# Expert weights in packets of 32 KB, column halves in alternating groups, and a gather of its own for the first expert

**Trace summary.** One profiled execution on the slowest core, in us unless ns is written; L12 is line 12 of the kernel. 1 busy time (PEld: TensorE's weight loads), 2 busy tenths in 40 slices (PEclk: granted clock), 3 DMA queues, 4 the chain that ended last, 5 costly groups with the idle time before them and its releaser, 6 DMA issues.

```text
span 1295.9 us, 15431 instructions
## 1 busy us (share of the span) xinstructions
PE 1208.1 (93%) x6185; PEld 624.2 (48%) x6185; DVE 408.6 (32%) x816; ACT 246.8 (19%) x482; POOL 5.6 (0%) x25
## 2 busy tenths in 40 slices
PE   7999999999999999999889999999898989999896
PEld 5889877877943333333333333333333333333332
DVE  7742455546451123221112222111211222221113
ACT  6543445523430001000000000000000000000001
POOL 1000000000000000000000000000000000000000
PEclk9999899999999999999999999999999999999999
DMA  9735323133989999999999999999999999999994
GB/s 308 254 105 197 129 82 114 66 130 131 347 347 388 428 430 430 428 428 428 429 430 429 428 428 430 427 428 429 430 429 429 430 426 429 429 429 429 428 429 167
DMA packets 56779, 450.76 MB, mean 348 GB/s; under 512 B 11620, under 2 KB 12932, under 8 KB 32036
## 3 DMA queue, kind: packets, MB, share of 16 engines
q1 hardware_dynamic: 56372, 448.27, 83.8%
q10 hardware_dynamic: 336, 1.44, 0.4%
HBM read 448.64 MB, written 1.05 MB: 347 GB/s over the span
## 4 chain that ended last, share of the span: by engine, by line
PE 60%; DMA 36%; DVE 2%; issue 1%; ACT 1%; SPq 0%; DVEq 0%
DMA ring<-in_w_gate_up 32%; PE ps L1753 17%; PE ps L1797 10%; PE ps L1354 5%; PE ps L1356 4%; PE ps L1355 4%; PE ps L1703 3%; PE ps L1448 3%; PE ps L1712 3%; DMA extra<-in_w_gate_up 3%; DMA ring<-in_w_in 1%; PE ps L1579 1%; PE ps L1615 1%; PE ps L1779 1%; PE ps L1590 1%
## 5 line engine op out<-in xcount | busy, mean ns | idle before, releaser
L1242 DVE TENSOR_SCALAR early<-ps 128x512 f32<-128x512 f32 x32 | 22.1, 692 | 689.1 <-PE ps L1753 689.1
L1753 PE MATMUL ps<-ring,hT 128*64 128x512 f32 x752 | 173.2, 600 | 27.3 <-DMA ring<-in_w_gate_up 22.3
L1753 PE MATMUL ps<-ring,mT 128*64 128x512 f32 x768 | 175.3, 595 | 23.7 <-DMA ring<-in_w_gate_up 23.5
L1797 PE MATMUL ps<-ring,early 128*64 128x512 f32 x768 | 171.4, 595 | 0.0
L1753 PEld LDWEIGHTS ps<-ring,hT 128*64 128x64 f32 x752 | 57.3, 138 | 134.0 <-issue 132.6
L1753 PEld LDWEIGHTS ps<-ring,mT 128*64 128x64 f32 x768 | 58.2, 136 | 131.0 <-issue 129.4
L812 ACT ACTIVATE early<-early 128x512 f32<-128x512 f32 x32 | 20.2, 631 | 522.6 <-DVE early L1242 522.6
L1797 PEld LDWEIGHTS ps<-ring,early 128*64 128x64 f32 x768 | 53.0, 137 | 100.0 <-issue 100.0
L1354 PE MATMUL ps<-hT_high,ring_high 128*128 128x256 f32 x288 | 87.3, 303 | 1.3 <-PE ps L1356 0.9
L1224 DVE TENSOR_TENSOR xs<-ps,xs 128x1024 f32<-128x1024 f32 x66 | 80.4, 1220 | 15.7 <-PE ps L1712 14.0
L1355 PE MATMUL ps<-hT_low,ring_high 128*128 128x256 f32 x288 | 83.0, 288 | 0.0
(11 more groups left out here) (299 smaller groups left out, 1296.2 us busy)
## 6 DMA issues: line engine op xcount, KB each, us to landing
ring<-in_w_gate_up SPq DMA_DIRECT2D x95, 2048.0 KB, 32.3
ring<-in_w_down SPq DMA_DIRECT2D x48, 2048.0 KB, 34.6
extra<-in_w_gate_up SPq DMA_DIRECT2D x32, 2048.0 KB, 32.2
extra<-in_w_down SPq DMA_DIRECT2D x16, 2048.0 KB, 34.8
ring<-in_w_in SPq DMA_DIRECT2D x11, 2048.0 KB, 8.4
ring<-in_w_mem_kv SPq DMA_DIRECT2D x2, 2048.0 KB, 10.4
ring<-in_w_out SPq DMA_DIRECT2D x2, 2048.0 KB, 7.6
ring<-in_w_in SPq DMA_DIRECT2D x4, 512.0 KB, 7.1
```

Source lines behind the costliest of these rows:

```text
L1242: v.tensor_scalar(gm.rearrange("p (k n) -> p k n", k=2), gu[:, :, :, 0], LIMIT, None, ALU.min).then_inc(g_clamped, 1)
L1753: i = mm(ps[half, k, :], x_of[:, c, :], w, start=c == 0, stop=c == KC - 1)
L1797: i = mm(ps[half, 5, :], lhs, places[pos][:, 1024 * r + 512 * h:1024 * r + 512 * h + 512], start=s == 0 and r == 0, stop=s == 1 and r == 3)
```

**Old kernel.**

| | us |
|---|---|
| median of 3 runs | 1295.27 (1295.05 to 1298.9) |
| the profiled execution's own time | 1298.17 |
| its span | 1295.9 |
| TensorE busy in the span | 1208.1 (93%) |
| VectorE busy | 408.6 (32%) |
| ScalarE busy | 246.8 (19%) |
| DMA, mean over the span | 348 GB/s, 450.76 MB |

**Computes.**

```python
def moe_ffn(h, w_router, b_router, w_gate_up, b_gate_up, w_down, b_down):
    logits = (hf @ w_router + b_router).astype(jnp.float32)
    top_val, top_idx = lax.top_k(logits, TOP_K)          # 4 of 32
    gate = jax.nn.softmax(top_val, axis=-1)
    ...
    def expert_block(args):
        e, toks = args
        xt = h_pad[toks]
        gu = xt @ w_gate_up[e] + b_gate_up[e]            # 1024 -> 2048
        g = jnp.minimum(gu[:, 0::2], SWIGLU_LIMIT)
        u = jnp.clip(gu[:, 1::2], -SWIGLU_LIMIT, SWIGLU_LIMIT)
        act = (u + 1.0) * g * jax.nn.sigmoid(SWIGLU_ALPHA * g)
        return act @ w_down[e] + b_down[e]               # 1024 -> 1024
    ...
x = x + moe_ffn(rms_norm(x, g_ffn[l]), ...)
return rms_norm(x, g_final)
```

**Modification.**

- Gate/up weights: a block pair is one transfer of 4 MB, four consecutive rows (32 KB) on a partition. Down weights: the whole 4 MB matrix is one transfer, eight consecutive rows (32 KB) on a partition. The ring is four places of 4 MB. The first two experts' blocks and the down weights of every eighth expert still come in halves of 2 MB.
- The column halves no longer take the first and the last half of the columns, but alternating groups of eight floats (four gate/up pairs, so four units), so that the order of the activations fits the eight rows a partition.
- First expert: only its own 64 columns are selected and gathered before it starts; the other three experts' columns are gathered in its turn and the next one's. The products of the down bias go into the scatter of the first expert's output.
- The small loads (biases, final gain) are issued by SyncE; the rounding of the gate/up bias happens during the output projection. The prefix sums of the router use bfloat16.

```diff
+        quads = [quad_of(extra, 0), quad_of(ring, 4), quad_of(ring, 8), quad_of(ring, 0)]
+        def place_of(pos):
+            return quads[pos // 2][:, 4096 * (pos % 2):4096 * (pos % 2) + 4096]
...
-            def slot_load(j, s, e, first=False):
-                if s < KC // 2:
-                    src = w_gate_up[0, bass.ds(e, 1)].rearrange("a (s p k) n -> (a p) s (k n)", p=P, k=2)[:, s, :]
-                else:
-                    src = w_down[0, bass.ds(e, 1)].rearrange("a (s m k) n -> (a m) s (k n)", m=P, k=4)[:, s - KC // 2, :]
-                pos = (BLOCKS * j + s - (not (first and BLOCKS * j + s < 3))) % SLOTS
-                sp.dma_start(places[pos], src).then_inc(slot_full[pos], 16)
+            def rows_of_block(e, i):
+                if i < 2:
+                    return w_gate_up[0, bass.ds(e, 1)].rearrange("a (s p k) n -> (a p) s (k n)", p=P, k=4)[:, i, :]
+                return w_down[0, bass.ds(e, 1)].rearrange("a (m k) n -> (a m) (k n)", k=8)
+            def half_load(e, s, pos):
+                src = rows_of_block(e, s // 2)[:, 4096 * (s % 2):4096 * (s % 2) + 4096]
+                sp.dma_start(place_of(pos), src).then_inc(slot_full[pos], 16)
+            def whole_load(e, j, i):
+                quad = (3 * j + i) % 4
+                sp.dma_start(quads[quad], rows_of_block(e, i)).then_inc(slot_full[2 * quad], 16)
...
-                for s in range(skip, BLOCKS):
-                    sp.wait_ge(ring_used, BLOCKS * (NE * level + 2 * GE * q + j) + s - SLOTS + (0 if skip else 1))
-                    slot_load(j, s, 2 * GE * q + j)
-            item(0, 0, 1, 3)
+                n = NE * level + 2 * GE * q + j
+                for i in range(3):
+                    if in_halves(j, 2 * i):          # j == 7, down weights
+                        for s in (2 * i, 2 * i + 1):
+                            sp.wait_ge(ring_used, BLOCKS * n + s - SLOTS + 1 + later)
+                            half_load(2 * GE * q + j, s, 2 * ((3 * j + i) % 4) + s % 2)
+                    else:
+                        sp.wait_ge(ring_used, BLOCKS * n + 2 * i + 1 - SLOTS + 1 + later)
+                        whole_load(2 * GE * q + j, j, i)
+            for s in (3, 4, 5):
+                sp.wait_ge(ring_used, s - 2)
+                first_load(1, s)
+            item(0, 0, 2, 1)
...
+            def gather_own():
+                t.wait_ge(own_selected, 1)
+                for c in range(KC):
...
+                    for b in range(TB):
+                        i = mm(ps[:, 2 + c // 4, CAP * (c % 4):CAP * (c % 4) + CAP], xview[:, b, c // 4, c % 4, :],
+                               S[:, b, 0:CAP], start=b == 0, stop=b == TB - 1)
...
+            def every_other(w, h):
+                return w.rearrange("p (m h x) -> p m h x", h=2, x=8)[:, :, h, :]
...
-                            col = 2 * F * (c % 2) + F * h + 512 * k
-                            w = places[pos][:, col:col + 512] if whole else spare[2 * (c % 2) + h][:, 512 * k:512 * k + 512]
+                            col = 2 * F * (c % 2) + F * k
+                            if whole:
+                                w = every_other(place_in_turn(level, q, j, c // 2)[:, col:col + F], h)
+                            else:
+                                w = every_other(spare[2 * (c % 2) + k], h)
                             i = mm(ps[half, k, :], x_of[:, c, :], w, start=c == 0, stop=c == KC - 1)
...
-                    if first and c in (1, 3):
-                        gather(level, g, c // 2 + 2, 4 + c // 2)
...
+                if opening and j == 0:
+                    gather_rest(0)
+                    gather_rest(1)
...
-                bias_turn = first and isinstance(level, int)
-                if bias_turn:
-                    t.wait_ge(gT_ready, 1)
-                    t.wait_ge(bdown_in, 16)
-                    down_bias(0)
```

More of the change, by code:

```diff
@@ L217, in hybrid_layer @@
         i8 = reused(TB, 8).bitcast(U32)
-        idxf = reused(TB, 8)
         nm = reused(TB)
@@ L363, in hybrid_layer, with quad_of @@
         z = ps[0:HD, 0, 0:64].rearrange("p (k c) -> p k c", k=2)
[L366 to L370, removed]
+        def quad_of(m, s):
+            return m[:, s:s + 4, :].rearrange("p s n -> p (s n)")
+        quads = [quad_of(extra, 0), quad_of(ring, 4), quad_of(ring, 8), quad_of(ring, 0)]
@@ L372, in hybrid_layer, with one_of_first_two @@
+        def place_of(pos):
+            return quads[pos // 2][:, 4096 * (pos % 2):4096 * (pos % 2) + 4096]
         spare = [mT[:, :, :].rearrange("p c t -> p (c t)")[:, 0:1024], mT[:, :, :].rearrange("p c t -> p (c t)")[:, 1024:2048],
                  early[:, 0:1024], early[:, 2048:3072]]
+        FIRST_PLACE = {(0, 0): 0, (0, 1): 1, (0, 2): 2, (0, 4): 3, (0, 5): 4,
+                       (1, 0): 5, (1, 1): 6, (1, 2): 7, (1, 3): 0, (1, 4): 1, (1, 5): 2}
+        def one_of_first_two(level, q, j):
+            return isinstance(level, int) and isinstance(q, int) and level == q == 0 and j < 2
@@ L375, in in_spare, with in_halves @@
         def in_spare(level, q, j, s):
[L377 to L384, removed]
+            return one_of_first_two(level, q, j) and (j, s) == (0, 3)
+        def in_halves(j, s):
+            return j == 2 * GE - 1 and s >= KC // 2
@@ new lines, in arrival_of, with place_in_turn @@
+        def arrival_of(level, q, j, s):
+            if one_of_first_two(level, q, j):
+                pos = FIRST_PLACE[(j, s)]
+                return pos, 1 if BLOCKS * j + s < 9 else 2
+            quad = 3 * j + s // 2
+            pos = 2 * (quad % 4)
+            if s % 2 and in_halves(j, s):
+                return pos + 1, 2 + PAIRS * level + q
+            return pos, 6 * (PAIRS * level + q) + quad // 4 + 1
+        def place_in_turn(level, q, j, s):
+            if one_of_first_two(level, q, j):
+                return place_of(FIRST_PLACE[(j, s)])
+            return place_of(2 * ((3 * j + s // 2) % 4) + s % 2)
@@ L386, in hybrid_layer @@
+        REST_BANK = (6, 7, 2, 6)
+        SECOND_GROUP = {1: 0, 2: 1, 3: 3}
         block = ctx.enter_context(nc.Block())
@@ L478, in _ @@
             for s in (0, 1):
-                slot_load(0, s, 0, True)
+                first_load(0, s)
+            for part in range(3):
+                sp.dma_start(bias_raw[NE * part:NE * part + NE, :], b_gate_up[0]).then_inc(biases_in, 16)
+            sp.dma_start(bdown[:], b_down[0]).then_inc(bdown_in, 16)
             sp.wait_ge(merged_ready, 2 * KC)
-            slot_load(0, 5, 0)
-            slot_load(1, 0, 1)
+            first_load(0, 5)
+            first_load(1, 0)
             sp.wait_ge(out_done, 4)
-            slot_load(0, 2, 0, True)
@@ L485, in _ @@
-            slot_load(1, 1, 1)
+            first_load(0, 2)
+            first_load(1, 1)
+            sp.wait_ge(bias_rounded, 3)
+            sp.dma_start(gfin, g_final.partition_broadcast(P)).then_inc(gain_in, 16)
             sp.wait_ge(out_done, KC)
-            rows = w_gate_up[0, 0, 768:1024, :].rearrange("(p k) n -> p k n", k=2)
-            sp.dma_start(mT[:, :, :].rearrange("p c t -> p (c t)"), rows[:, 0, :]).then_inc(spare_full, 16)
-            sp.dma_start(spare[2], rows[:, 1, 0:F]).then_inc(spare_full, 16)
@@ L490, in _ @@
[L490 to L494, removed]
-                for s in range(skip, BLOCKS):
-                    sp.wait_ge(ring_used, BLOCKS * (NE * level + 2 * GE * q + j) + s - SLOTS + (0 if skip else 1))
-                    slot_load(j, s, 2 * GE * q + j)
-            item(0, 0, 1, 3)
-            for j in range(2, 2 * GE):
+            rows = w_gate_up[0, 0].rearrange("(s p k) n -> p s k n", p=P, k=4)[:, 1]
@@ new lines, in _, with item @@
+            sp.dma_start(mT[:, :, :].rearrange("p c t -> p (c t)"), rows[:, 2, :]).then_inc(spare_full, 16)
+            sp.dma_start(spare[2], rows[:, 3, 0:F]).then_inc(spare_full, 16)
+            sp.dma_start(spare[3], rows[:, 3, F:2 * F]).then_inc(spare_full, 16)
+            first_load(0, 4)
+            first_load(1, 2)
+            def item(level, q, j, later=0):
+                n = NE * level + 2 * GE * q + j
[7 more added lines that the diff above has]
+                        whole_load(2 * GE * q + j, j, i)
@@ L502, in _ @@
+            for s in (3, 4, 5):
+                sp.wait_ge(ring_used, s - 2)
+                first_load(1, s)
+            item(0, 0, 2, 1)
+            for j in range(3, 2 * GE):
                 item(0, 0, j)
@@ L775, in scale_rows @@
                                  ).then_inc(rows_scaled, 1)
-            for j in range(5):
-                square_of(j)
+            square_of(0)
+            square_of(1)
+            a.wait_ge(biases_in, 48)
+            round_bias(0)
+            square_of(2)
+            square_of(3)
+            round_bias(1)
+            square_of(4)
             copy_rows(0)
@@ L782, in _ @@
             square_of(6)
+            round_bias(2)
             square_of(7)
@@ L796, in _ @@
```

(166 more changed lines are left out.)

64 lines of the change are left out of this document (30 added, 34 removed).

**Effect.** Slower: a run takes 0.92% more time than it did.

The changed kernel took 1310.06 us (median of 5 runs, 1306.41 to 1312.54) against 1298.9 us for the kernel before beside it: ratio 1.0092, 95% interval 1.0065 to 1.0118. That is slower by 11 us; 1296 us, no change, had been forecast, and the time lies outside the range.

A forecast was written before the change was run, and what follows sets the result against it. The prediction took the end to be set by the weight stream's restart, its DMA rate and TensorE's work behind the last transfers. -6 + 1 + 2.5 + 3.6 gave about plus 1 us: 1296 us, range 1286 to 1303.

The forecast's parts named there:

- the rate: Expert weight stream: doubling packets and transfers wins between 0.3 and 1.2%, taken as 0.7%, minus 6 us.
- the opening: First experts: down product 6 us sooner, but the next transfer waits for two slots, plus 1; third transfer, plus 2.5.
- the tail: End of the kernel: last gate/up slot lands as 4 MB, four chunks instead of two follow it, plus 3.6 us.
- The bound: From 400 us on: the end is set by the stream's restart, its rate, and TensorE's work behind the last transfers.
- the pause: Opening of the kernel before: the weight stream stops until 390.2 us, when the fifth slot is given back; 377.5 MB follow.
- The second pause: Opening: the third 4 MB transfer waits for half of the second down product, near 414 us, plus 2 to 3.
- The named risk: Weight stream: 32 KB packets bring no rate, opening and tail stay to be paid, about 1303 us; slower by over 0.3%: 0.30.

The follow-up runs named there:

- its repeat: The changed kernel run again, unaltered, as reference for the variants: 1305.58 us, 1.0059 of the kernel before.
- the other four variants: The changed kernel with third expert in halves (1301.52 us); no down-bias products (1304.69); every transfer in halves (1301.12); adjacent columns plus opening and tail halves (1293.59).

**Why the prediction was wrong.**

The forecast was a sum of four terms, -6 for the rate, +1 and +2.5 for the opening, +3.6 for the tail: 1296 us. The kernel took 1310.06, 11 us more than the 1298.9 beside it.

**The bound was right.** Expert weights stream at the DMA engines' rate, so the end is the moment of the restart, plus the bytes at that rate, plus what TensorE does behind the last landing.

**The rate was right.** Doubling the packets to 32 KB was taken to give 0.7%. Measured over 780 us it went from 334.50 to 336.63 MB, 0.64%: on the 377.5 MB behind the pause, 880.3 us became 874.7, minus 5.6. With every transfer put back to 2 MB and packets of 16 KB it was 334.53 MB again; packet and transfer doubled together, so which of the two gives the rate is not shown. The Trainium skill, "DMA: Bandwidth & Descriptors", section "Where 436 GB/s comes from", puts the ceiling of the 16 ports at 435.2 GB/s; the 432 GB/s here lie just under it, and leave little for packets larger still. The same section has loads from HBM bound lower, near 358 GB/s; here, with one core in use, the weights come from HBM at 429 to 432 GB/s, and the measurement decides.

**The tail was right.** Four of the eight chunks of gate/up products (eight products each) instead of two behind the last landing were taken at plus 3.6; from that landing to the end it took 30.7 instead of 27.0 us.

**The opening failed, and it is the main cause of the slower time.** The DMA engines stood still for 24.5 instead of 7.7 us between 360 and 430 us. The step that gathering only the first expert's own columns ends its down product 6 us sooner, at 387.7 us, was wrong: it ended at 394.57. The forecast has no term for the length of that gather. It took 7.35 us for 32 products of 64 columns, as long as the 7.32 us for the 32 products of 256 columns that gathered all four experts before, so nothing was saved. The new layout puts four consecutive rows on a partition, so the gather's stationary operand is read with a step of four floats instead of two. A weight load of 128x128 then took 328 ns instead of 196, in every gather. Behind 256 columns that is nearly hidden (eight of them 2.18 instead of 1.93 us); behind 64 columns nothing hides it, and 32 of them took 7.35 us. With the one change that the gathers read adjacent columns (every size the same; the output is then wrong, so it is a probe and not a fix), the load took 192 ns and the own gather 3.52 us. From the start of the gather to the end of the first down product it was then 30.3 us, against 38.1 in the changed kernel and 36.2 before: with fast loads the 6 us are there.

**The clock followed.** While the own gather ran, TensorE showed busy throughout but spent the time loading weights for short products. Before it ended, from about 362.5 us, the granted clock fell to 0.50, that is 1.2 of 2.4 GHz, and it stayed there until 369 us. Such a fall during the own gather, of some 7 us, is in all five profiles with the step of four floats, and in neither of the two with adjacent columns. The first expert's gate/up stage, 16.96 us from 363.78, took 14.34 us with adjacent columns. Slow loads and clock together delay the restart by 7.9 us, 3.8 in the own gather, 2.6 in the gate/up stage and 1.4 in the rest of the first gather and the transposes:

| | gather starts | stream restarts | between |
|---|---|---|---|
| before | 357.31 | 390.16 | 32.9 |
| changed | 356.43 | 398.04 | 41.6 |
| adjacent columns | 354.26 | 388.00 | 33.7 |
| adjacent columns, opening and tail in halves | 354.12 | 384.43 | 30.3 |

**The second pause was mis-sized too.** The third transfer of 4 MB was put near 414 us with 2 to 3 us of pause; it was issued at 426.2, behind some 7.6 us without traffic. Of the 12 us, 7 are the lateness of the first down product. From its end to that issue it took 31.6 us where the forecast has 26.3 (387.7 to 414). The slow loads have little part in this: with adjacent columns it still took 30.7. The products of the down bias, moved ahead of the second down product, and a granted clock of 0.54 to 0.61 from 416 to 424 us do. Without the bias products, and with the clock at 1.00 there, it took 25.4 us. Why the clock falls a second time stays open: in the profiles it did so in the changed kernel, in its repeat and with adjacent columns alone, and not in the other four variants.

**The sum, put right.** The DMA engines stood still for 24.5 instead of 7.7 us between 360 and 430 us, plus 16.8; rate minus 5.6; tail plus 3.7. That makes 14.9, and the profiled spans differ by 14.7 (1310.6 against 1295.9). The reverse shows the same: with adjacent columns, the third expert in halves, and two more halves ahead of the tail, the kernel, still with 32 KB packets nearly everywhere, took 1293.59 us against 1305.58 for the changed kernel beside it, and 0.9989 of the kernel before. The gain in rate should have put it lower still, near 0.9957; those some 4 us stay open.

**The named risk was another one.** Large packets without any gain in rate, at 1303 us, was given as the strongest way to slower. The time went past that by the opening instead. The 4 MB pieces were counted rightly as a cost, and alone they do not explain the loss: with every transfer in halves the kernel still took 1301.12 us, 1.0039 of before, though that gives up the gain in rate as well. Nor do the slow loads alone: with adjacent columns and everything large kept it took 1302.45 us, 1.0050 of before.

How much each of the two parts, slow loads and large pieces, costs alone is known only roughly, since these single variants differ from the changed kernel by 1 to 5 us and the changed kernel itself lay at 1.0092 and 1.0059 of before in two sets of runs.

**What to carry to other kernels.**

When a new memory layout makes transfers larger, look at who else reads along that layout: here the permuted weights forced a wider step on the gather's stationary operand, and the price came out where products are short and TensorE sets the pace. In a stream bound by DMA, a microsecond lost by another engine is covered in the steady part, as far as that engine has slack, and can cost up to its full length in the opening, where it delays the transfers themselves. A second pause can take such a gain back: the restart came 7.9 us sooner with fast loads, counted from the gather's start, and the median only 1 to 5. A larger piece costs one piece's products at the end. Price short matmuls by their weight loads, not by their columns.

**What was not expected of the hardware.**

- A float32 weight load of 128 columns took 190 to 192 ns with adjacent floats, 196 with a step of two and 328 with a step of four. The Trainium skill, "SBUF — State Buffer", section "Door 1: The DMA port swizzle", speaks of lines of 16 bytes in SBUF that need at least two hits each to hide their access. The rows agree: two floats of each line are used at step two, one at step four. Its count of four floats as the reach of a free step does not hold for this load; the measured 328 ns decides.
- The granted clock fell to 0.50 while the engine showed 100% busy. Busy time in the profile is thus no promise of the full clock.
- In the steady part, the changed kernel's waits for 4 MB are longer and fewer (up to 2.6 us each), and the mean clock there is 0.98 instead of 1.00. DMA sets the pace there, and the bytes moved did not fall.
- The alternating groups of eight floats as the moving operand are not slower: 32 gate/up products took 6.87 us, and in the kernel before 56 took 12.02, which is 6.87 for 32.
